# Hybrid decoder layer on eight cores: modulation rows by DRAM scratch and broadcast DMA instead of matmuls

## The chip, the cores and the metric

The kernel runs on all 8 cores of one Trainium2 chip. Each core runs the same program on its own share: one prompt sequence of 2048 tokens and 16 single-token samples. The cores do not talk to each other. The metric is the device time of the slowest core in microseconds (us).

A core has a matmul engine (TensorE, PE in the rows; its weight loads are PEld), a vector engine (DVE), a scalar engine (ACT), GpSimd (POOL) and a sync engine (SP) that only issues DMAs here. POOL issues DMAs too. The two issue on different DMA queues: POOL's is q0 ("software"), SP's is q1 ("hardware"). Both are worked off by the same 16 DMA engines of the core.

## The reference, cut to what matters

```python
mod = (silu(c) @ w_ada + b_ada).reshape(B, 6, D)     # six vectors of D = 1024 per sequence
shift_m, scale_m, gate_m, shift_f, scale_f, gate_f = mod
h = rmsnorm(x, g_mix) * (1 + scale_m) + shift_m
proj = h @ w_in                                      # retention heads and an RG-LRU block
...
x = x + gate_m * (concat(ret_out, lru_out) @ w_out)
h = rmsnorm(x, g_ffn) * (1 + scale_f) + shift_f
uc = causal_dwconv(h @ w_up_conv)                    # width 3 over time
x = x + gate_f * ((gelu(uc) * (h @ w_up_gate)) @ w_down)
y = rmsnorm(x, g_final)
```

The same layer runs for the prompt (2048 tokens of one sequence on each core) and for the samples (one token each, with states). The prompt's six modulation vectors are the same for all its tokens.

## The kernel before, in words

**Tiles and stages.** The prompt is 16 tiles of 128 tokens with tokens on partitions. The first stage is the mixer: a start, a hand-ordered piece for tiles 0 to 3, and then slots tau = 4 to 15 of some 18 us and more, one tile each. In slot tau PE does the projections of tile tau, retention of tile tau-1, the output projection (`pe_O`) of tile tau-5, and the transpose (`pe_x`) of the normed tile tau+4. The second stage is the feed-forward, four passes s = 0 to 3 of 512 tokens, each over 22 chunks m of the hidden width (16 up-projection matmuls a chunk) and then the down projection. From slot 12 on the normed tile tau+4 is one of the feed-forward's. In slots 11 to 14 a group g of samples is worked off (`pe_s_group`): its retention states, 1 MB, are loaded by SP (`sp_load_S` into `s_S`; the DMA rows print 0.5 KB for it), multiplied on PE, updated on DVE and stored.

**What sets the order.** The program of every engine is written out by hand, slot by slot. Engines meet only at semaphores: each PSUM bank has a `full` and a `free` one, each DMA destination its own. PE, ACT, DVE, POOL and SP each work strictly in their written order.

**Modulation vectors.** `pe_ada` multiplies silu(c) with a 512-column piece of `w_ada` (12 pieces hb, two for each vector; pieces 6 to 11 in slots 4 to 9), and DVE adds the bias. The result `modT[:, j, k, n]` has features on partitions: feature 128k+p of vector j lies at partition p, column k. Column n = 16 is the prompt. The normed tiles have tokens on partitions, so they need each vector as a row copied to all 128 partitions.

**How a row comes about before.** `pe_row` takes half a vector: four fp32 matmuls, each with one `modT` column broadcast to 128 columns against the identity (so 8 matmul records a half row in the trace), into a PSUM bank. `act_row` copies the bank to SBUF. A row is two halves. `gate_m` is made in slot 4 in banks 3 and 2; `sh_row` and `gs_row` of the feed-forward in slot 11, four halves through the one bank 5; `gate_f` in pass 0 after chunk m = 15, two halves through bank 5. (`gs_row` is g_ffn * (1 + scale_f), from `gsf`.) The mixer's own shift and scale rows, made at the start in the same way, are not touched.

**Buffers.** `gate_m`, `gate_f` and one rotary table lie in the same SBUF bytes. `sh_row` and `gs_row` of the feed-forward take the place of the mixer's, so they may be written only after tile 15 has been scaled (`hs` at 12) and shifted (`hh` at 12).

**Weights.** POOL loads them while buffers come free: `w_ada` pieces in the mixer (one reload in each of slots 4, 6, 7, 8 and 9, and piece 6 just before slot 4), then the up-projection weights in groups of four chunks, and the down projection. Chunks 16 to 19 (`wc4`, `wg4`) and 20, 21 (`wc5`, `wg5`) can be loaded only after the last x1 tiles have been stored, in pass 0.

Of the kernel before, what the change touches and what calls it, by code (L numbers as in the profile page):

```python
# [14 lines left out]
D = 1024  # L15
# [62 lines left out]
class Fills:  # L78
# [12 lines left out]
    def up(self, bank, *key):  # L91
# [8 lines left out]
       "d_w0", "d_w1", "d_w2", "d_w3", "d_wri", "d_wout"] + ["d_win%d" % j for j in range(6)]  # L100
    + ["d_acc0", "d_acc1", "d_x1st0", "d_x1st1", "d_xr0", "d_xr1", "d_xr2", "d_xr3", "d_x1r", "d_out", "d_outT", "d_S", "d_So"]
    + ["identb", "sp", "cst", "scT", "mods", "gsmh", "row", "sq", "rr", "hs", "he", "hh", "rs_in", "rs", "ret", "rot", "tg", "sqr",
       "scan", "hc", "cat", "xci", "xcb", "bnd", "gsf", "xm"]
    + ["s_sq", "s_lg", "s_red", "s_rs", "s_h", "s_xl", "s_qk", "s_xc", "s_qT", "s_qm", "s_krbf", "s_tg", "s_th", "s_la", "s_m", "s_hl", "s_vpe",
# [7 lines left out]
def declare(nc):  # L112
# [36 lines left out]
    dout("o_clsT", [128, 4, 3, NS])  # L149
    dout("o_cfsT", [128, NFF, 2, NS])  # L150
    d["x1_scr"] = nc.dram_tensor("x1_scr", [SEQ, D], F32, kind="Internal").ap()
    return d
# [320 lines left out]


def sp_slot(e, G, B, S, F, tau):
    if tau >= 12:
        sp_store_S(e, G, B, S, F, tau - 12)
    if tau + 5 < NT + 4:
        sp_load_x(e, G, B, S, tau + 5)
    if tau == 11:  # L480
        e.wait_ge(S["s_prod"], 1)
        sp_load_S(e, G, B, S, 0)
# [3 lines left out]
    if tau + 1 < NT:  # L486
        sp_load_tab(e, G, B, S, F, tau + 1)
    if 6 <= tau:
        sp_store_x1(e, G, B, S, tau - 6)
# [35 lines left out]
def sp_ffn(e, G, B, S, F):  # L525
    for s in range(NST):
        if s >= 1:
            sp_store_y(e, G, B, S, 4 * s - 1)
        if s + 1 < NST:
            sp_load_x(e, G, B, S, NT + 4 * s + 5)  # L530
        if s == 0:
            sp_sample_ffn(e, G, B, S, F)
            e.wait_ge(S["full7"], F.up("7", "swo"))
            e.wait_ge(S["d_outT"], 16 * 3)
            e.dma_start(out=B["gfin"][:], in_=G["row_g_final"].partition_broadcast(128)).then_inc(S["d_gfin"], 16)
# [336 lines left out]
def pe_bg(e, B, S, F, tau):  # L872

    if tau in ADA_SLOT:
        pe_ada(e, B, S, F, ADA_SLOT[tau])
    if tau == 4:
        for half in range(2):
            e.wait_ge(S["free5"], F.up("5", "ada", 4 + half))
            pe_row(e, B, S, F, "32"[half], ("gm", half), half, lambda k: B["modT"][:, 2, k, 16:17])
    if tau == 10:  # L880
# [10 lines left out]
        i.then_inc(S["full5"], 1)  # L891
    if tau == 11:
        for half in range(2):
            e.wait_ge(S["free5"], F.up("5", "ada", 6 + half))
            pe_row(e, B, S, F, "5", ("fsh", half), half, lambda k: B["modT"][:, 3, k, 16:17])
        e.wait_ge(S["gsf"], 1)
        for half in range(2):
            pe_row(e, B, S, F, "5", ("fgs", half), half, lambda k: B["gsf"][:, k:k + 1])

# [115 lines left out]
def pe_ffn_bg(e, B, S, F, s, m):  # L1015
    if (s, m) == (0, 15):
        for half in range(2):
            e.wait_ge(S["free5"], F.up("5", "ada", 10 + half))
            pe_row(e, B, S, F, "5", ("gf", half), half, lambda k: B["modT"][:, 5, k, 16:17])
    if (s, m) == (0, 8):  # L1020
# [246 lines left out]
def act_bg(e, B, S, F, tau, c):  # L1267
    if tau == 4:
        e.wait_ge(S["free01"], F.up("01", "qk", 3))
        for half in range(2):  # L1270
            act_row(e, B, S, F, "32"[half], "gm", half, B["gate_m"])
    if tau == 9:
# [10 lines left out]
    if tau == 12:  # L1283
# [4 lines left out]
        e.activation(B["s_m"][:], B["s_m"][:], AF.Sqrt, scale=-0.25, bias=B["quarter"][:, 0:1]).then_inc(S["s_m"], 1)  # L1288
    if tau == 11:
        e.wait_ge(S["hs"], NT - 4)  # L1290
        e.wait_ge(S["hh"], NT - 4)
        for half in range(2):
            act_row(e, B, S, F, "5", "fsh", half, B["sh_row"])
        for half in range(2):
            act_row(e, B, S, F, "5", "fgs", half, B["gs_row"])

# [78 lines left out]
def act_ffn_bg(e, B, S, F, s, m):  # L1375
    if (s, m) == (0, 15):
        for bank in out_banks(NT - 1):
            e.wait_ge(S["free" + bank], F.up(bank, "O", NT - 1))
        for half in range(2):
            act_row(e, B, S, F, "5", "gf", half, B["gate_f"])  # L1380
    if (s, m) == (0, 12):
# [69 lines left out]
def dve_scale(e, B, S, F, T):  # L1451

    if T == 4:
        e.wait_ge(S["free3"], F.up("3", "gs", 1))
    if T == NT:
        e.wait_ge(S["free5"], F.up("5", "fgs", 1))
    e.wait_ge(S["rr"], T + 1)
    x = xbuf(B, T)
    e.scalar_tensor_tensor(x[:], x[:], B["rstd"][:, T % 4:T % 4 + 1], B["gs_row"][:], ALU.mult, ALU.mult).then_inc(S["hs"], 1)  # L1459
# [106 lines left out]
def dve_x1(e, B, S, F, T, half):  # L1566
# [4 lines left out]
    if half == 0:  # L1571
        if T == 0:
            e.wait_ge(S["free2"], F.up("2", "gm", 1))
            e.wait_ge(S["full5"], F.up("5", "ada", 6))
# [217 lines left out]
def dve_ffn(e, B, S, F, c):  # L1792
    cfw = VFM["cfw"][0]
    for s in range(NST):
# [34 lines left out]
        for t in range(4):  # L1829
# [3 lines left out]
            for cb in range(2):  # L1833
# [6 lines left out]
                if T == 0 and cb == 0:  # L1840
                    e.wait_ge(S["free5"], F.up("5", "gf", 1))
                e.wait_ge(S["full" + bank], F.up(bank, "dn", n))
# [165 lines left out]
def pool_shift(e, B, S, F, T):  # L2008

    e.wait_ge(S["hs"], T - 3)  # L2010
    if T >= 5:
        e.wait_ge(S["full5"], F.up("5", "x", T - 1))
    e.tensor_tensor(B["h"][:], xbuf(B, T)[:], B["sh_row"][:], ALU.add).then_inc(S["hh"], 1)  # L2013

# [399 lines left out]
```

## Time and profile before

| | |
|---|---|
| median of 3 runs | 959.28 us (957.31 to 962.37) |
| the profiled execution's own time | 964.58 us |
| span of its slowest core (core 0) | 963.0 us; the other cores 946.0 to 961.7 us |
| mean granted TensorE clock, cores 0, 1, 6, 7 | 0.933 to 0.939 |
| mean granted TensorE clock, cores 2 to 5 | 0.958 to 0.962 |
| core 0: PE, DVE, ACT, POOL busy | 88%, 58%, 44%, 33% of the span |
| moved by DMA on core 0 | 108.94 MB |

The profile shows one execution on its slowest core. All times are in us from the start of that core's span unless they are marked ns. The granted clock is a share of full speed: 1.00 is 2.4 GHz, 0.50 is 1.2 GHz, and values between are means over a stretch. DMA sizes are those of the destination.

### The profile page before, as it was taken

How to read it: one execution, taken by the hardware profiler on the slowest of the kernel's cores; microseconds unless marked ns; L12 is line 12 of the kernel's file. 1: busy time of each engine (PE TensorE's matmuls, PEld its weight loads, DVE VectorE, ACT ScalarE, POOL GpSimd, SP SyncE). 2: the span in 40 equal slices, each digit the busy share in tenths (PEclk: the TensorE clock that was granted, in tenths of full speed). 3: DMA queues.
4: the chain of work that ended last, by engine and by line, in shares of the span. 5: the costliest groups of instructions: out<-in, count | busy, mean ns of one | idle time of the engine just before them, and what ended most of it. 6: DMA issues, size and time to landing. Idle time of an engine off the chain costs nothing.

```text
span 963.0 us, 16168 instructions; the slowest of 8 cores (946.0 to 963.0 us)
## 1 busy us (share of the span) xinstructions
PE 851.9 (88%) x5202; PEld 423.0 (44%) x5202; DVE 560.5 (58%) x986; ACT 420.5 (44%) x713; POOL 322.4 (33%) x427
## 2 busy tenths in 40 slices
PE   1387775999888889999999899999999999999996
PEld 1343333554444444444444464444444444444442
DVE  0274583699987676665454532576426763366643
ACT  3137454788676474564133312344324433243310
POOL 4123445587667554473114022111231103300000
PEclk9998897999999997788889979999999999999999
DMA  8999319288624454599999953310152002340002
GB/s 187 204 196 205 73 24 186 57 166 198 166 89 132 98 144 154 159 164 152 190 244 183 169 98 88 88 44 1 29 136 78 25 1 66 88 128 4 1 28 84
DMA packets 51906, 108.94 MB, mean 113 GB/s; under 512 B 10336, under 2 KB 20208, under 8 KB 50544
## 3 DMA queue, kind: packets, MB, share of 16 engines
q0 software_dynamic: 19920, 53.22, 34.6%
q1 hardware_dynamic: 31904, 54.68, 17.2%
q8 instruction: 44, 0.72, 0.3%
q14 instruction: 38, 0.31, 0.1%
HBM read 124.60 MB, written 21.82 MB: 152 GB/s over the span
## 4 chain that ended last, share of the span: by engine, by line
PE 68%; DVE 10%; DMA 7%; issue 7%; POOL 5%; ACT 2%; DVEq 0%; SPq 0%; POOLq 0%; ACTq 0%
PE ps L968 16%; PE ps L964 16%; PE ps L996 16%; PE ps L661 6%; DMA sb_wada<-w_ada 5%; PE ps L834 4%; PE ps L910 2%; PE ps L638 1%; PE ps L674 1%; POOL sb_h L2013 1%; PE ps L653 1%; DMA sb_s_S<-st_ret 1%; PE ps L1051 1%; DMA sb_xt<-xp 1%; DVE sb_xc L1559 1%
## 5 line engine op out<-in xcount | busy, mean ns | idle before, releaser
L968 PE MATMUL ps<-sb_hT,sb_wg 128*128 128x512 bf16 x704 | 172.1, 389 | 0.3 <-DVE sb_aT L1820 0.3
L964 PE MATMUL ps<-sb_hT,sb_wc 128*128 128x512 bf16 x704 | 172.2, 389 | 0.0
L1810 DVE SCALAR_TENSOR_TENSOR sb_ac<-ps,sb_vfm,sb_ac 128x511 f32<-128x511 f32 (+1 forms) x176 | 131.8, 749 | 55.5 <-ACT sb_ac L1318 38.5
L661 PE MATMUL ps<-sb_win,sb_hT 128*128 128x512 bf16 x512 | 129.1, 410 | 0.5
L968 PEld LDWEIGHTS ps<-sb_hT,sb_wg 128*128 128x128 bf16 x704 | 69.9, 100 | 88.3 <-issue 20.3
L964 PEld LDWEIGHTS ps<-sb_hT,sb_wc 128*128 128x128 bf16 x704 | 70.0, 100 | 85.6 <-issue 17.8
L996 PE MATMUL ps<-sb_wdn_hi,sb_aT 128*128 128x512 bf16 x448 | 103.4, 383 | 0.0
L1317 ACT ACTIVATE sb_ucar<-ps 128x2 f32<-128x2 f32 x88 | 15.2, 173 | 200.6 <-PE ps L964 200.6
L1844 DVE TENSOR_TENSOR sb_yt<-ps,sb_gate_f 128x512 f32<-128x512 f32 x32 | 21.8, 690 | 107.7 <-PE ps L996 62.6
L2013 POOL TENSOR_TENSOR sb_h<-sb_xt,sb_sh_row 128x1024 bf16<-128x1024 f32 x26 | 64.4, 2477 | 55.2 <-DVE sb_xt L1459 39.3
L661 PEld LDWEIGHTS ps<-sb_win,sb_hT 128*128 128x128 bf16 x512 | 51.8, 104 | 67.4 <-issue 26.6
L1318 ACT ACTIVATE sb_ac<-ps,sb_vfm 128x512 f32<-128x512 f32 x88 | 68.0, 773 | 0.0
L996 PEld LDWEIGHTS ps<-sb_wdn_hi,sb_aT 128*128 128x128 bf16 x448 | 44.3, 99 | 54.0 <-issue 2.4
L674 PE MATMUL ps<-sb_hT,sb_win 128*128 128x512 bf16 x256 | 63.5, 402 | 4.5 <-DVE sb_x1t L1577 3.5
L996 PE MATMUL ps<-sb_wdn_lo,sb_aT 128*128 128x512 bf16 x256 | 62.2, 387 | 0.5 <-DVE sb_s_xn L1880 0.5
L2267 POOL TENSOR_SCALAR sb_ms<-sb_ss 128x1 f32<-128x1 f32 x16 | 3.0, 188 | 174.2 <-ACT sb_junk L1372 148.7
L1820 DVE TENSOR_TENSOR sb_aT<-sb_ac,ps 128x512 bf16<-128x512 f32 x88 | 59.7, 678 | 1.6 <-ACT sb_ac L1324 1.6
L1324 ACT ACTIVATE sb_ac<-sb_ac 128x512 f32<-128x512 f32 x88 | 55.2, 628 | 5.9 <-DVE sb_ac L1810 5.9
L1117 ACT ACTIVATE sb_hT<-ps 128x1024 bf16<-128x1024 bf16 x32 | 32.7, 1022 | 45.2 <-PE ps L653 43.2
L1372 ACT ACTIVATE sb_junk<-sb_yt 128x1024 bf16<-128x1024 f32 x13 | 13.7, 1056 | 82.6 <-DMA sb_yt<-x_scr 48.2
L2003 POOL TENSOR_SCALAR sb_ms<-sb_ss 128x1 f32<-128x1 f32 x32 | 6.5, 204 | 122.2 <-ACT sb_aT L1111 68.6
L630 PE MATMUL ps<-sb_scT,sb_wada 128*128 128x17 bf16 x384 | 11.8, 173 | 35.6 <-DMA sb_wada<-w_ada 35.6
(286 smaller groups left out, 1323.3 us busy)
## 6 DMA issues: line engine op xcount, KB each, us to landing
sb_wada<-w_ada POOLq DMA_DIRECT2D x12, 1024.0 KB, 18.2
sb_tab<-c_rope SPq DMA_DIRECT2D x16, 512.0 KB, 9.3
sb_xt<-x_scr SPq DMA_DIRECT2D x16, 512.0 KB, 4.0
yp<-sb_yt SPq DMA_DIRECT2D x15, 512.0 KB, 4.9
sb_win<-w_in POOLq DMA_DIRECT2D x6, 1024.0 KB, 54.8
sb_x1t<-xp POOLq DMA_DIRECT2D x12, 512.0 KB, 6.8
x_scr<-sb_x1t SPq DMA_DIRECT2D x12, 512.0 KB, 5.3
sb_yt<-x_scr POOLq DMA_DIRECT2D x12, 512.0 KB, 5.7
```

Of the source, the lines that this page charges most:

```text
L661: i = e.matmul(ps, hT[:, kc, cols(T % 4)], B["win%d" % j][:, kc, :], start=kc == 0, stop=kc == 7)
L674: m = e.matmul(B["ps" + bank][:, :], B["win%d" % j][:, kc, cols(c)], hT[:, kc, :], start=kc == 0, stop=kc == 7)
L834: i = e.matmul(B["ps" + bank][:, :], lhsT, B["wout"][:, kc, cols(cb, 512)], start=kc == 0, stop=kc == 7)
L964: i = e.matmul(B["ps" + bu][:, :], wc[:, c, kc, :], B["hT0"][:, kc, :], start=kc == 0, stop=kc == 7)
L968: i = e.matmul(B["ps" + bg][:, :], wg[:, c, kc, :], B["hT0"][:, kc, :], start=kc == 0, stop=kc == 7)
L996: i = e.matmul(B["ps" + bank][:, :], B["aT"][:, m, cols(t)], wdn(B, m)[:, cols(cb, 512)], start=m == order[0], stop=m == order[-1])
L1117: e.activation(norm_out(B, T)[:, :, cols(T % 4)], B["ps" + bank][:, :].bitcast(BF16).rearrange("p (k t) -> p k t", k=8), AF.Copy).then_inc ...
L1318: e.activation(B["ac%d" % (m % 3)][:], B["ps" + bu][:, :], AF.Identity, bias=B["vfm"][:, cfb + m:cfb + m + 1], scale=B["vfm"][:, cfw + m * ...
L1324: e.activation(B["ac%d" % ((m - 1) % 3)][:], B["ac%d" % ((m - 1) % 3)][:], AF.Gelu_apprx_tanh).then_inc(S["u_gelu"], 1)
L1810: i = e.scalar_tensor_tensor(ac[:, sh:512], B["ps" + bu][:, 0:512 - sh], B["vfm"][:, o:o + 1], ac[:, sh:512], ALU.mult, ALU.add)
L1820: e.tensor_tensor(B["aT"][:, m - 1, :], B["ac%d" % ((m - 1) % 3)][:], B["ps" + bg][:, :], ALU.mult).then_inc(S["free" + bg], 1)
L2013: e.tensor_tensor(B["h"][:], xbuf(B, T)[:], B["sh_row"][:], ALU.add).then_inc(S["hh"], 1)
```

## The change

Eight half rows are taken out of PE and ACT. Instead SP stores each of the four vectors from `modT` (or `gsf`) to a DRAM scratch tensor `row_scr`, and later loads the row from there to all 128 partitions. A store moves 128 x 8 single elements of 4 bytes (feature 128k+p from partition p); a load reads one row of 4 KB for each of 128 partitions, 512 KB in all.

```diff
+    d["row_scr"] = nc.dram_tensor("row_scr", [4, D], F32, kind="Internal").ap()
...
+ROW_ADA = [5, 7, 9, 11]
+def sp_store_row(e, G, B, S, F, r):
+    if r >= 1:
+        e.wait_ge(S["d_row"], 16 * r)
+    if r == 2:
+        e.wait_ge(S["gsf"], 1)
+        src = B["gsf"][:]
+    else:
+        e.wait_ge(S["free5"], F.up("5", "ada", ROW_ADA[r]))
+        src = B["modT"][:, (2, 3, 4, 5)[r], :, 16]
+    e.dma_start(out=G["row_scr"][r].rearrange("(k p) -> p k", p=128), in_=src, allow_slow_non_contiguous=True).then_inc(S["d_row"], 16)
+def sp_load_row(e, G, B, S, r):
+    name, sem = (("gate_m", "d_gate"), ("sh_row", "d_frow"), ("gs_row", "d_frow"), ("gate_f", "d_gate"))[r]
+    e.wait_ge(S["d_row"], 16 * (4 if r == 3 else 3 if r else 1))
+    e.dma_start(out=B[name][:], in_=G["row_scr"][r].partition_broadcast(128)).then_inc(S[sem], 16)
...
 def sp_slot(e, G, B, S, F, tau):
...
         sp_load_x(e, G, B, S, tau + 5)
+    if tau == 4:
+        sp_store_row(e, G, B, S, F, 0)
+    if tau in (6, 8, 10):
+        sp_store_row(e, G, B, S, F, tau // 2 - 2)
     if tau == 11:
+        e.wait_ge(S["hs"], NT - 4)
+        e.wait_ge(S["hh"], NT - 4)
+        sp_load_row(e, G, B, S, 2)
+        sp_load_row(e, G, B, S, 1)
         e.wait_ge(S["s_prod"], 1)
         sp_load_S(e, G, B, S, 0)
...
         sp_load_tab(e, G, B, S, F, tau + 1)
+    if tau == 4:
+        e.wait_ge(S["free01"], F.up("01", "qk", 3))
+        sp_load_row(e, G, B, S, 0)
...
         if s == 0:
+            for bank in out_banks(NT - 1):
+                e.wait_ge(S["free" + bank], F.up(bank, "O", NT - 1))
+            sp_load_row(e, G, B, S, 3)
             sp_sample_ffn(e, G, B, S, F)
```

In `pe_bg`, `pe_ffn_bg`, `act_bg` and `act_ffn_bg` the calls of `pe_row` and `act_row` for these four rows are removed with their waits. On DVE four waits change from PSUM semaphores to `d_frow` and `d_gate`, and one wait on `d_frow` is added on POOL (`pool_shift` of tile 16):

```diff
     if T == NT:
-        e.wait_ge(S["free5"], F.up("5", "fgs", 1))
+        e.wait_ge(S["d_frow"], 32)
...
         if T == 0:
-            e.wait_ge(S["free2"], F.up("2", "gm", 1))
+            e.wait_ge(S["d_gate"], 16)
...
-                    e.wait_ge(S["free5"], F.up("5", "gf", 1))
+                    e.wait_ge(S["d_gate"], 32)
```

The rows below are the instruction order of an engine (line, operation, output and inputs, shape, and in brackets the semaphores waited for). Lines after the change are shifted by up to 37. First SP in slot 4 before, from the load of tile 8 (`xt`, one buffer) to that of tile 10:

```order
L467 DMA sb_xt<-xp 128x1024 [waits hh]
L452 DMA sb_tab<-c_rope 128x1024 [waits free01]
L467 DMA sb_xt<-xp 128x1024 [waits hh]
L452 DMA sb_tab<-c_rope 128x1024 [waits free01]
L467 DMA sb_xt<-xp 128x1024 [waits hh]
```

and the same stretch after, from the load of tile 9:

```order
L468 DMA sb_xt<-xp 128x1024 [waits hh]
L489 DMA row_scr<-sb_modT 128x8x1 [waits free5]
L453 DMA sb_tab<-c_rope 128x1024 [waits free01]
L495 DMA sb_gate_m<-row_scr 128x1024 [waits free01,d_row]
L468 DMA sb_xt<-xp 128x1024 [waits hh]
```

The store has come between the loads of tile 9 and of table 5, and the load of `gate_m` behind the table, with a wait of SP for the store to land.

SP in slot 11 before, from the store of x1 tile 4: tile 16 is loaded for the feed-forward, then the first group of sample states, then table 12.

```order
L472 DMA x_scr<-sb_x1t_175 128x1024 [waits d_acc0]
L467 DMA sb_xt<-x_scr 128x1024 [waits hh,d_x1st0]
L522 DMA sb_s_S<-st_ret 128x16x128 [waits s_prod]
L452 DMA sb_tab<-c_rope 128x1024 [waits free01]
L472 DMA x_scr<-sb_x1t_177 128x1024 [waits d_acc1]
```

After, from the load of tile 16:

```order
L468 DMA sb_xt<-x_scr 128x1024 [waits hh,d_x1st0]
L495 DMA sb_gs_row<-row_scr 128x1024 [waits hs,hh,d_row]
L495 DMA sb_sh_row<-row_scr 128x1024 [waits d_row]
L556 DMA sb_s_S<-st_ret 128x16x128 [waits s_prod]
L453 DMA sb_tab<-c_rope 128x1024 [waits free01]
L473 DMA x_scr<-sb_x1t_177 128x1024 [waits d_acc1]
```

The two row loads stand between tile 16 and the sample states.

PE at the end of slot 11 before (`pe_retT`, the rows, `pe_scores`, `pe_s_group`):

```order
L834 MATMUL ps<-sb_wout,sb_catl_164 128x512 x4
L820 MATMUL ps<-sb_identb,sb_ret_144 128x128 x4
L638 MATMUL ps<-sb_ident,sb_modT 128x128 x8
L638 MATMUL ps<-sb_ident,sb_gsf 128x128 x8
L792 MATMUL ps<-sb_qkT_163 128x128 x4
L910 MATMUL ps<-sb_s_S,sb_s_QM 16x128 x16
L917 MATMUL ps<-sb_s_vg,sb_s_krbf 128x512 x4
```

and after:

```order
L871 MATMUL ps<-sb_wout,sb_catl_164 128x512 x4
L857 MATMUL ps<-sb_identb,sb_ret_144 128x128 x4
L829 MATMUL ps<-sb_qkT_163 128x128 x4
L936 MATMUL ps<-sb_s_S,sb_s_QM 16x128 x16
L943 MATMUL ps<-sb_s_vg,sb_s_krbf 128x512 x4
```

Only the row matmuls are gone; what PE does next there is the scores of tile 11 and then the sample group, which reads `s_S`.

## Rows read from the trace of the kernel before

**Rows 1.** Page: busy time of the engines, and the chain by engine.

```profile
PE 851.9 (88%) x5202; PEld 423.0 (44%) x5202; DVE 560.5 (58%) x986; ACT 420.5 (44%) x713; POOL 322.4 (33%) x427
...
PE 68%; DVE 10%; DMA 7%; issue 7%; POOL 5%; ACT 2%; DVEq 0%; SPq 0%; POOLq 0%; ACTq 0%
```

**Rows 2.** Stretches of core 0: length, busy (x instructions), granted clock, DMA share, GB/s.

```profile
360.00:516.00 156.00, 152.17 (x739) 69.98 (x737) 92.63 (x170) 66.06 (x113) 64.09 (x80) 0.80 0.87 179
...
610.00:963.00 353.00, 343.77 (x1641) 157.47 (x1638) 197.66 (x323) 121.44 (x248) 49.03 (x69) 0.99 0.19 52
```

**Rows 3.** Timeline of slot 4's end: start, length, instruction, idle before it.

```profile
166.23 1.01 PE L630 MATMUL ps<-sb_scT,sb_wada 128*128 128x17 bf16 x32 [4.83 <-DMA sb_wada<-w_ada]
167.09 3.64 PE L638 MATMUL ps<-sb_ident,sb_modT 128*128 128x128 f32 x16
...
170.57 0.39 PE L792 MATMUL ps<-sb_qkT 128*128 128x128 bf16 x4
...
172.03 0.38 PE L684 MATMUL ps<-sb_xcb,sb_wr 128*128 128x512 bf16 x1 [1.08 <-DVE sb_modT L1447]
```

**Rows 4.** Stretches of slot 4, columns as in rows 2.

```profile
161.00:166.20 5.20, 0.40 (x4) 0.14 (x2) 0.00 (x0) 1.63 (x3) 2.17 (x4) 0.50 1.07 230
166.20:170.40 4.20, 4.17 (x47) 4.20 (x48) 0.00 (x0) 0.60 (x1) 0.00 (x0) 0.50 0.95 177
```

**Rows 5.** Timeline of slot 11's end, SP's issues and PE.

```profile
299.78 0.33 SPq L467 DMA_DIRECT2D sb_xt<-x_scr  x1
...
300.32 0.80 SPq L522 DMA_DIRECT2D sb_s_S<-st_ret  x1
...
308.01 1.13 PE L638 MATMUL ps<-sb_ident,sb_modT 128*128 128x128 f32 x8
...
314.88 0.39 PE L792 MATMUL ps<-sb_qkT 128*128 128x128 bf16 x4
...
315.88 3.65 PE L910 MATMUL ps<-sb_s_S,sb_s_QM 128*16 128x128 f32 x32 [0.61 <-ACT sb_gs_row L1100]
```

**Rows 6.** DMA issues from 300.0 to 301.1: engine, count, KB, us to landing.

```profile
sb_xt<-x_scr SPq DMA_DIRECT2D x1, 512.0 KB, 5.4
sb_s_S<-st_ret SPq DMA_DIRECT2D x1, 0.5 KB, 8.4
```

**Rows 7.** Chain of waits in slot 12: start, length, what.

```profile
332.99 9.56 DMA sb_s_S<-st_ret
```

**Rows 8.** SP's issues from 549 to 560, then their landings.

```profile
550.16 7.95 SPq L578 DMA_DIRECT2D o_cfsT<-sb_f_cs  x1
558.26 1.43 SPq L535 DMA_DIRECT2D sb_gfin<-row_g_final  x1
...
sb_gfin<-row_g_final SPq DMA_DIRECT2D x1, 512.0 KB, 5.9
...
o_cfsT<-sb_f_cs SPq DMA_DIRECT2D x1, 176.0 KB, 11.8
```

**Rows 9.** Core 6, the same sample matmuls at a mixed clock.

```profile
311.73 4.46 PE L910 MATMUL ps<-sb_s_S,sb_s_QM 128*16 128x128 f32 x32 [0.41 <-ACT sb_gs_row L1100]
```

**Rows 10.** Timeline of pass 0: POOL's issue of `wg5`, PE from chunk 15's end.

```profile
513.26 0.79 POOL L2188 DMA_DIRECT2D sb_wg<-w_upg  x1
...
520.01 1.05 PE L638 MATMUL ps<-sb_ident,sb_modT 128*128 128x128 f32 x8
...
522.87 1.89 PE L964 MATMUL ps<-sb_hT,sb_wc 128*128 128x512 bf16 x8
...
537.23 1.89 PE L964 MATMUL ps<-sb_hT,sb_wc 128*128 128x512 bf16 x8
```

**Rows 11.** DMA of 500 to 560: queue shares, and that issue's landing.

```profile
q0 software_dynamic: 4260, 8.30, 88.7%
q1 hardware_dynamic: 5487, 2.23, 14.8%
...
sb_wg<-w_upg POOLq DMA_DIRECT2D x1, 512.0 KB, 21.7
```

## What the change should do to the time

> **What bounds the kernel now.** I read the page first: PE is busy 88% of the span and makes up 68% of the chain that ended last [rows 1]. ACT, which the change also relieves, has 2% of that chain, so the eight removed copies count only where PE waits for them. Then the stretches. After 610 PE is busy 344 of 353 us at almost full clock [rows 2]: nothing there is touched, so the time after equals what is gained or lost by 610. From 360 to 516 PE is busy 152 of 156 us at a granted clock of 0.80 while the DMA engines are 0.87 busy [rows 2]: there both PE and the weight loads are near their limit, and a gain on PE holds only as far as the weights come earlier too. Last I went to the timeline at the three places where the rows are made, and to what PE needs next at each. The question everywhere is the same: PE had to make the row, but while it did, something it needs next was landing.
>
> The sum is made against core 0 of the profiled execution, whose own time is 964.58 us, 5.3 us above the median of 959.28; I carry the difference over to the median.
>
> **Slot 4, `gate_m`.** What goes: PE ran the two half rows from 167.09 and reached the scores at 170.57 [rows 3]. The piece of `w_ada` before them takes 1.01 from 166.23, so without the rows the scores start at 167.24: 3.3 us earlier. What follows the scores (the mask on DVE, the bias add, then PE's gate matmuls at 172.03 [rows 3]) is a short chain that starts from them and moves along, and so do the tile loads, which wait for POOL's shift, which waits for DVE. Two things take some back. First the clock: PE idled before 166.2 and got 0.50 from 161 to 170.4 [rows 4]. The rows filled that slow stretch; without them the next projection starts at about 169.3 and runs 1.1 us of it at half speed, which costs 0.5 us. Second the DMA: PE waited 4.83 us for a `w_ada` piece [rows 3] with the DMA engines at 1.07 [rows 4], and the new store of 1,024 single elements joins the queues in just that time. The trace has no store of 4 bytes. Its nearest is `o_cfsT`, 2,816 runs of 64 bytes: the second such store landed 11.8 us after issue [rows 8], so 1,024 runs take at most 11.8 x 1024/2816 = 4.3 us. From below it is 0, since the store stands behind tile 9 and ahead of a rotary table on SP's own queue, and so mostly pushes back the table, which is not needed for another slot. The bytes are few, and of the price measured for `o_cfsT` part was queueing; I take 0.4. The row load waits for the store, so it comes after the `w_ada` piece. Term: 3.3 - 0.5 - 0.4 = 2.4 us (from -1.5 to 2.8).
>
> A rule of the Trainium skill speaks against this store. By its page DMA: Bandwidth & Descriptors, Rules for kernel authors, a strided last dimension becomes one descriptor per element. By that rule each store is 1,024 descriptors, 64 to an engine, and if each cost what `o_cfsT` paid, the term would be 3.3 - 0.5 - 4.3 = -1.5 us in place of 2.4. No run so far shows such a store; what slow stores would do here is the second rival.
>
> **Slots 6, 8 and 10.** The other three stores stand behind the tile load and ahead of a rotary table on SP's queue. The table is used at the next slot's start, later than 4.3 us of delay could reach, and DVE's wait for the row's data comes a slot or more later. I count them at nothing; if the cover were gone, each would cost at most that 4.3.
>
> **Slot 11, `sh_row` and `gs_row`.** What goes: PE and ACT took turns through the one bank, four halves with PE at 308.01 first and the scores only at 314.88, so 6.9 us [rows 5]. PE's next need after the scores is the first group of sample states, at 315.88 [rows 5]. Before, those states were long there: issued at 300.32 and landed 8.4 later, at 308.7 [rows 5, 6], while PE was busy with the rows. Without the rows PE would want them at 308.01 + 1.0 = 309.0. But now the two row loads stand between tile 16 and the states on SP's queue, and they must be served first. Their price is not in the trace, so bounds. Tile 16 landed at 299.78 + 5.4 = 305.2 and the 1 MB of states behind it at 308.7 [rows 5, 6]: 3.5 us, so 1.8 for 512 KB. The one broadcast of a 4 KB row in the trace, `gfin`, landed at 558.26 + 5.9 = 564.2, the store ahead of it on the queue at 550.16 + 11.8 = 562.0 [rows 8]: 2.2 us. At most a row holds the queue for the whole 5.9 of `gfin`. I take 2.2, since it is the same transfer. Two rows make the states land at 313.1, and PE's sample matmuls start at 313.3 in place of 315.88: 2.6 earlier. PE now idles for some 4 us in front of them, where before it was idle for 0.8 at a time. On core 6 the same 32 matmuls, at a mixed clock, took 4.46 us in place of 3.65 [rows 9, 5], so I charge 0.8. The term is 2.6 - 0.8 = 1.8 us, from 3.4 (1.8 a row, no clock loss) to -5.4 (5.9 a row). It is carried on in full: behind the sample matmuls hang DVE's state update, POOL's masks for the next group and then its shift of tile 16, and with that SP's next load of states, which is 9.56 us of the chain in slot 12 [rows 7].
>
> What is queued behind the new waits in this slot: on SP, nothing waits longer, since the load of tile 16 already waits for `hh` at 12. Table 12 and the store of an x1 tile land some 4.4 us later, both needed more than 10 us after. DVE's and POOL's new wait for `d_frow` is in slot 12, after 324, and the rows land by about 310.
>
> **Pass 0, `gate_f`.** What goes: 522.87 - 520.01 = 2.9 us of PE [rows 10]. What PE meets earlier then: the weights of chunks 20 and 21. The last, `wg5`, was issued at 513.26 and took 21.7 [rows 10, 11], landing at 535.0, and PE reached chunk 20 at 537.23 [rows 10], so there are only 2.3 us to gain, before anything is added. And `gate_f`, 512 KB, is loaded by SP in this very stretch, in which POOL's queue alone takes 88.7% of the DMA engines and SP's 14.8% on top [rows 11]. It delays `wg5` by between 0 and the 5.9 of `gfin`; with the 1.8 that 512 KB took above, 0.5 is left of the 2.3. Term: 0.5 us (from 2.3 to -3.6).
>
> **The sum.** 2.4 + 1.8 + 0.5 = 4.7 us of 964.58, or 0.49%; from the median, 954.5 us. That is on the edge of what a measurement of this kernel can tell from no change (about 0.5%, or 4.8 us). Of the 13 us of PE time that the rows took from 167 to 523, a good third stays.
>
> **The rivals.**
> (1) All of it stays: the broadcasts are hidden, because they overlap tile 16 and the states on the 16 engines, and `wg5` is not held up. Then slot 4 gives 2.8, slot 11 3.4 to 6.7 (6.9 less 0.2 where the states land as before), pass 0 2.3: about 10 us, 949.5. For it speaks that 1 MB of states landed only 3.5 us behind tile 16; against it that DMAs of one queue landed in their order here, so that the rows come before the states [rows 5, 6, 8].
> (2) The element stores are slow: 4.3 us taken from slot 4 leaves -1.5 there, and the sum is 1.8 + 0.5 - 1.5 = 0.8 us: 958.5. For it speaks that the `w_ada` piece is all that PE waits for there, with the DMA engines full [rows 3, 4]; against it, that the 11.8 us of `o_cfsT` hold its queueing too [rows 8].
> (3) The broadcasts are slow, on the other side. If one row holds SP's queue for 5.9 us, the states land at 308.7 + 11.8 = 320.5, PE starts them 4.6 later than before plus 0.8 for the clock, and `wg5` is late by 3.6. With 2.4 from slot 4: 5.4 + 3.6 - 2.4 = 6.6 us slower, 965.9. It decides from about 3.6 us a row in slot 11, where the slack of 315.88 - 308.7 = 7.2 us is used up. All 128 partitions read one 4 KB row of DRAM, and no row tells how well that scales while other queues are full; against it stands the 2.2 above.
>
> **How the numbers follow.** The forecast has a chance of 0.50, with its own range of 951.5 to 957.5 (1.1 us a row more or less in slot 11, 0.5 either way in pass 0, and the spread between cores). Rival 1 has 0.20, rival 2 0.18, rival 3 0.12. The range for 8 in 10 reaches from 949 to 961: down to rival 1, up past rival 2 and half way to rival 3. The border for faster by over 0.5% is 954.5, the forecast itself: half of its chance and a little more goes to faster, and with rival 1 that makes 0.47. Slower by over 0.5% is most of rival 3: 0.10. The rest, 0.43, is within 0.5%.
>
> **What the new profile would show.** In slot 4: the scores right behind the `w_ada` piece, and that piece's wait near 5 us (at 9 it is rival 2). In slot 11: PE waiting for `s_S` for some 4 us in front of the sample matmuls (near 0: rival 1; over 10: rival 3), the two row loads landing some 2 us apart, and the states 4 to 5 us later after their issue than the 8.4 before. In pass 0: PE waiting one or two us for `wg` at chunk 20. From 610 on the same 353 us. What would make all this wrong is a change in the stretch of granted clock 0.80, which costs more than any term here and which I hold fixed.

## The result: the changed kernel is 2% slower

The changed kernel took 981.23 us (median of 4 runs, 978.66 to 983.05), the kernel before on the same chip 958.91 us (957.31 to 962.37). The ratio is 1.0203, with a 95% interval from 1.0169 to 1.0238: about 20 us slower, where 4.7 us faster was forecast. It lies outside the range, and past the rival on the slow side (965.9). Medians here include executions that something on the chip disturbed; ratios and intervals leave these out, and for padded_64 below too few others were left for an interval.

The page of the profiled execution, of its slowest core (core 1, span 977.1 us), begins so:

```profile
PE 831.2 (85%) x5138; PEld 410.3 (42%) x5138; DVE 557.7 (57%) x986; ACT 415.8 (43%) x705; POOL 321.8 (33%) x427
...
PE 56%; DMA 20%; DVE 8%; issue 6%; POOL 6%; ACT 2%; SPq 1%; DVEq 0%; POOLq 0%; ACTq 0%
PE ps L1022 14%; PE ps L990 14%; PE ps L994 14%; DMA sb_tab<-c_rope 5%; PE ps L698 4%; DMA sb_xt<-xp 3%; DMA sb_s_S<-st_ret 3%; PE ps L871 3%; DMA sb_xr<-xp 2%; DMA sb_wada<-w_ada 2%; POOL sb_h L2021 2%; PE ps L936 1%; DMA sb_wg<-w_upg 1%; 
```

PE is busy 831.2 us in place of the 851.9 of [rows 1], with 64 instructions fewer, as it should be, and yet its share of the chain fell from 68% to 56%, while that of DMA rose from 7% to 20%. Two names stand out: the rotary tables (`sb_tab`), whose delay the forecast had counted as covered, and the prompt tiles (`sb_xt`), for which it had no delay at all.

The stretches of core 1, columns as in [rows 2]:

```profile
145.00:175.00 30.00, 14.61 (x142) 8.55 (x142) 9.88 (x27) 10.50 (x20) 12.33 (x23) 0.69 0.99 122
175.00:305.00 130.00, 107.07 (x740) 53.82 (x739) 96.51 (x184) 84.98 (x119) 77.43 (x88) 0.91 0.76 123
360.00:516.00 156.00, 145.57 (x834) 71.83 (x832) 105.91 (x196) 78.25 (x130) 68.00 (x83) 0.96 0.84 178
624.00:977.00 353.00, 342.67 (x1635) 156.91 (x1633) 196.54 (x322) 120.94 (x247) 47.85 (x67) 0.99 0.18 52
```

and the first two of them on core 1 before:

```profile
145.00:175.00 30.00, 21.90 (x171) 13.73 (x169) 11.32 (x29) 14.32 (x23) 12.60 (x17) 0.77 0.80 147
175.00:305.00 130.00, 117.65 (x854) 61.66 (x852) 118.69 (x221) 99.79 (x147) 96.85 (x118) 0.99 0.59 138
```

The last 353 us have nearly the PE time of before [rows 2], 342.67 us and 343.77: the loss is all before 624. From 175 to 305, most of slots 5 to 10, PE is busy 107 of 130 us, before 117.65. From 145 to 175 the DMA engines are 0.99 busy and move only 122 GB/s; before, they moved 147 at 0.80, and in [rows 4] 177 and 230 at 0.95 and 1.07: busy, but with little to show for it. That is the first sign of what is wrong.

Now slot 4 on core 1. SP's issues (start, length, instruction):

```profile
154.07 0.33 SPq L468 DMA_DIRECT2D sb_xt<-xp  x1
154.49 0.40 SPq L489 DMA_DIRECT2D row_scr<-sb_modT  x1
154.97 6.08 SPq L453 DMA_DIRECT2D sb_tab<-c_rope  x1
184.86 0.33 SPq L495 DMA_DIRECT2D sb_gate_m<-row_scr  x1
185.28 0.38 SPq L468 DMA_DIRECT2D sb_xt<-xp  x1
190.42 0.33 SPq L453 DMA_DIRECT2D sb_tab<-c_rope  x1
```

and when the first three landed (KB, us after issue; the store has no time there):

```profile
sb_xt<-xp SPq DMA_DIRECT2D x1, 512.0 KB, 15.7
sb_tab<-c_rope SPq DMA_DIRECT2D x1, 512.0 KB, 32.8
row_scr<-sb_modT SPq DMA_DIRECT2D x1, 4.0 KB
```

The same two loads of core 1 before took 8.4 and 11.5:

```profile
sb_xt<-xp SPq DMA_DIRECT2D x1, 512.0 KB, 8.4
sb_tab<-c_rope SPq DMA_DIRECT2D x1, 512.0 KB, 11.5
```

SP came to the load of `gate_m`, which waits for the store, only at 184.86, so the store of 4 KB took up to 30 us. Table 5, behind it, landed at 187.8 (154.97 + 32.8). What waited for it (the last bracket is the idle time before, and what ended it):

```profile
171.95 1.00 PE L667 MATMUL ps<-sb_scT,sb_wada 128*128 128x17 bf16 x32 [8.70 <-DMA sb_wada<-w_ada]
...
187.93 1.22 DVE L1502 TENSOR_TENSOR sb_m<-ps,sb_tab 128x1024 f32<-128x1024 f32 x1 [12.42 <-DMA sb_tab<-c_rope]
...
190.71 5.12 PE L698 MATMUL ps<-sb_win,sb_hT 128*128 128x512 bf16 x16 [4.84 <-DVE sb_m L1504]
```

PE's wait for the piece of `w_ada` grew from 3.62 us on core 1 before to 8.70, the sign that the forecast had set for its second rival; then DVE stood 12.42 us for the table and PE behind DVE. The DMAs in the chain of core 1 between 140 and 340 (start, length, what) show that it went on so:

```profile
154.97 32.80 DMA sb_tab<-c_rope
...
211.72 19.28 DMA sb_tab<-c_rope
...
251.77 17.95 DMA sb_xt<-xp
...
324.22 10.66 DMA sb_s_S<-st_ret
```

The two in the middle are loads issued next to the stores of slots 6 and 8. The last is the load of the sample states in slot 11, of the kind that [rows 7] shows for slot 12.

To compare kernels by stage, this table holds when PE begins something, as a mean over the eight cores of one execution, in us against before. I worked it out from the starts in the traces. "Scores 5" are those of tile 5, which PE makes at the end of slot 5; "samples" are the first sample matmuls in slot 11, "chunks" those of pass 0.

| kernel | scores 5 | scores 6 | scores 8 | scores 10 | samples | chunk 0 | chunk 16 | pass 1 |
|---|---|---|---|---|---|---|---|---|
| before, us | 186.7 | 204.3 | 240.1 | 285.2 | 313.9 | 428.6 | 514.4 | 599.9 |
| after | +5.5 | +8.4 | +15.9 | +17.8 | +14.6 | +12.9 | +12.6 | +13.8 |
| stores_only | +9.7 | +10.5 | +24.0 | +25.0 | +24.9 | +22.9 | +20.3 | +21.6 |
| one_store | +9.3 | +9.3 | +9.7 | +9.8 | +9.9 | +7.1 | +4.3 | +6.5 |
| gate_m_by_matmul | -0.8 | +0.1 | +10.6 | +12.6 | +10.5 | +9.0 | +8.4 | +8.0 |
| stores_moved_back | +1.0 | +3.9 | +15.7 | +21.5 | +19.1 | +22.1 | +25.9 | +27.0 |
| own_neighbours | +12.2 | +15.8 | +26.8 | +30.1 | +27.1 | +25.2 | +26.3 | +27.3 |
| loads_only | -1.7 | -1.7 | -1.9 | -1.8 | -6.6 | -8.2 | -8.1 | -7.4 |
| dense_stores | -1.9 | -1.9 | -2.0 | -1.9 | -6.9 | -7.8 | -6.8 | -6.6 |
| padded_elements | -2.6 | -2.6 | -2.8 | -2.6 | -7.3 | -8.6 | -8.8 | -7.7 |
| padded_64 | -1.7 | -1.6 | -1.6 | -1.6 | -5.2 | -6.8 | -6.6 | -5.6 |
| transposed_rows | -2.1 | -2.1 | -2.3 | -1.6 | -5.9 | -8.9 | -7.1 | -7.3 |
| states_first | -1.7 | -1.7 | -1.8 | -1.3 | -8.0 | -10.8 | -8.6 | -8.6 |
| gate_f_late | -1.7 | -1.7 | -1.9 | -1.2 | -8.1 | -11.2 | -13.3 | -12.2 |

### The profile page after: what moved, and what is told of

Its sections match the earlier page's. It is cut to its first block, busy times and chain, and to the rows that moved or that the text cites. A ratio compares the mean times of both kernels' runs of the same rounds, so it can differ in the third digit from the quotient of the medians.

```text
span 977.1 us, 16029 instructions; the slowest of 8 cores (961.0 to 977.1 us)
## 1 busy us (share of the span) xinstructions
PE 831.2 (85%) x5138; PEld 410.3 (42%) x5138; DVE 557.7 (57%) x986; ACT 415.8 (43%) x705; POOL 321.8 (33%) x427
## 4 chain that ended last, share of the span: by engine, by line
PE 56%; DMA 20%; DVE 8%; issue 6%; POOL 6%; ACT 2%; SPq 1%; DVEq 0%; POOLq 0%; ACTq 0%
PE ps L1022 14%; PE ps L990 14%; PE ps L994 14%; DMA sb_tab<-c_rope 5%; PE ps L698 4%; DMA sb_xt<-xp 3%; DMA sb_s_S<-st_ret 3%; PE ps L871 3%; DMA sb_xr<-xp 2%; DMA sb_wada<-w_ada 2%; POOL sb_h L2021 2%; PE ps L936 1%; DMA sb_wg<-w_upg 1%; PE ps L711 1%; DMA x_scr<-sb_xr 1%
## 5 line engine op out<-in xcount | busy, mean ns | idle before, releaser
L990 PE MATMUL ps<-sb_hT,sb_wc 128*128 128x512 bf16 x704 | 168.0, 382 | 14.6 <-DMA sb_wg<-w_upg 14.6
L994 PE MATMUL ps<-sb_hT,sb_wg 128*128 128x512 bf16 x704 | 166.9, 380 | 0.0
L698 PE MATMUL ps<-sb_win,sb_hT 128*128 128x512 bf16 x512 | 132.0, 417 | 6.9 <-DVE sb_m L1504 6.7
L990 PEld LDWEIGHTS ps<-sb_hT,sb_wc 128*128 128x128 bf16 x704 | 68.9, 99 | 97.5 <-issue 16.7
L1328 ACT ACTIVATE sb_ucar<-ps 128x2 f32<-128x2 f32 x88 | 15.2, 173 | 204.5 <-PE ps L990 204.5
## 6 DMA issues: line engine op xcount, KB each, us to landing
sb_tab<-c_rope SPq DMA_DIRECT2D x16, 512.0 KB, 12.9
```

What stands on the lines that cost most here:

```text
L698: i = e.matmul(ps, hT[:, kc, cols(T % 4)], B["win%d" % j][:, kc, :], start=kc == 0, stop=kc == 7)
L990: i = e.matmul(B["ps" + bu][:, :], wc[:, c, kc, :], B["hT0"][:, kc, :], start=kc == 0, stop=kc == 7)
L994: i = e.matmul(B["ps" + bg][:, :], wg[:, c, kc, :], B["hT0"][:, kc, :], start=kc == 0, stop=kc == 7)
```

## The experiments

Three theories: the single elements of the stores (E), SP's own wait for the store in slot 4 (W), the four broadcast loads (L).

**Stores of 32-byte runs.**

```diff
-        src = B["modT"][:, (2, 3, 4, 5)[r], :, 16]
-    e.dma_start(out=G["row_scr"][r].rearrange("(k p) -> p k", p=128), in_=src, ...)
+        src = B["modT"][:, (2, 3, 4, 5)[r], 0, 0:8]
+    e.dma_start(out=G["row_scr"][r].rearrange("(p k) -> p k", k=8), in_=src)
```

> The changed kernel, but each store moves 128 runs of 32 contiguous bytes in place of 1,024 single elements (eight neighbouring numbers of each partition, so the rows hold other values than the vectors; waits, queues and loads are those of the change). Theory E (the single elements hold SP's queue and the tables and tiles behind them): 951 to 958 us, a store landing 3 to 6 us after issue, PE without its waits of 4 to 7 us in slots 5 to 11. Theory W (SP's own wait for a store in slot 4, however long the store is, puts tile 10 late): 968 to 981. Theory L (the four broadcast loads of 512 KB): 975 to 982.

Measured: ratio 0.9974 (0.9941 to 1.0007), median 960.79 us beside 963.27 of the kernel before, so by its time a little above the 951 to 958 of E. The wait of SP and the loads were all there, and the loss was gone. Slot 4 of core 1, KB and us to landing:

```profile
sb_tab<-c_rope SPq DMA_DIRECT2D x1, 512.0 KB, 12.8
row_scr<-sb_modT SPq DMA_DIRECT2D x1, 4.0 KB, 10.5
```

The store still landed later than expected, at the head of a full stretch, but the table stayed near its 11.5 of before. W and L fall as causes of the loss.

**No stores at all.**

```diff
-    if tau == 4:
-        sp_store_row(e, G, B, S, F, 0)
-    if tau in (6, 8, 10):
-        sp_store_row(e, G, B, S, F, tau // 2 - 2)
...
-    e.wait_ge(S["d_row"], 16 * (4 if r == 3 else 3 if r else 1))
-    ... in_=G["row_scr"][r].partition_broadcast(128)
+    ... in_=G["row_g_final"].partition_broadcast(128)
```

> The changed kernel without the four stores and the waits for them: the row loads stand where they stood and read the final norm's gain, so the rows hold other values. Theory E: 950 to 957 us. Theory W: 950 to 957 too. Theory L: 973 to 982, since all loads are still there. If it is at 950 the forecast's terms for PE hold; if it is at 958 or more, PE's relief is worth nothing even without stores.

Measured: 0.9966 (0.9941 to 0.9991), 3.3 us of the 963.27 beside it: faster, but by less than E had asked of this run (950 to 957 us; it took 959.55). This is what the relief of PE is worth with the broadcasts where the change put them.

**Before, with the stores.**

```diff
+    if tau == 4:
+        sp_store_row(e, G, B, S, F, 0)
+    if tau in (6, 8, 10):
+        sp_store_row(e, G, B, S, F, tau // 2 - 2)
```

> The kernel before, with all its row matmuls and copies, plus the four single-element stores at the change's places on SP's queue; nothing reads what they store, and SP waits for none in slot 4. Theory E: 975 to 990 us, the store in slot 4 some 20 us from issue to landing and PE waiting several us in each of slots 5 to 11. Theory W: 958 to 962. Theory L: 958 to 962.

Measured: 1.0237 (1.0176 to 1.0299). The stores alone, which nobody reads, do the whole harm and a little more, since here PE still makes the rows. The chain of its core 1 has tables and tiles in it as the changed kernel's has, and a piece of `w_ada` too, which POOL's queue loads:

```profile
152.45 35.97 DMA sb_tab<-c_rope
...
209.93 21.31 DMA sb_xt<-xp
...
252.85 17.69 DMA sb_wada<-w_ada
```

**`gate_m` as before, three stores left.**

```diff
+    if tau == 4:
+        for half in range(2):
+            pe_row(e, B, S, F, "32"[half], ("gm", half), half, lambda k: B["modT"][:, 2, k, 16:17])
...
-    if tau == 4:
-        sp_store_row(e, G, B, S, F, 0)
```

> The changed kernel with gate_m made as before, by matmuls in slot 4; the other three rows go by DRAM, with their stores in slots 6, 8 and 10. Theory E: the three stores that are left still cost, 965 to 978 us. Theory W: nothing waits in slot 4 now, so 954 to 960. Theory L: three of four loads are left, 972 to 980.

Measured: 1.0135 (1.0094 to 1.0176). In the table nothing is lost by scores 6, 10.6 us by scores 8 and 12.6 by scores 10. So the three stores cost, as E says, but not alike: nearly all of it falls in slots 7 and 8, behind the store of slot 6 and with that of slot 8 under way, and only 2.0 us in slots 9 and 10. The time alone would also fit L; dense_stores, which has all four loads, rules that out.

So it was E; but what of the elements costs? Their number, their place on the queue, or that they lie side by side?

**Each element on its own 512 bytes.**

```diff
-    d["row_scr"] = nc.dram_tensor("row_scr", [4, D], F32, kind="Internal").ap()
+    d["row_scr"] = nc.dram_tensor("row_scr", [4, D, 128], F32, kind="Internal").ap()
...
-    e.dma_start(out=G["row_scr"][r].rearrange("(k p) -> p k", p=128), in_=src, ...)
+    e.dma_start(out=G["row_scr"][r].rearrange("(k p) w -> p k w", p=128)[:, :, 0], in_=src, ...)
```

> The changed kernel, but each stored element lies on its own 512 bytes of the scratch; the loads read the final norm's gain, so the rows hold other values. The number of elements, queues and waits stay. Theory N (it is the number of single elements that costs): 2.0% slower than before, as the change, 978 to 986 us. Theory A (neighbouring 4-byte writes to the same few addresses hold each other up): like the 32-byte stores, 0.3% faster than before, 953 to 960 us; half way, 966 to 974, if both count.

Measured: 0.9911 (0.9879 to 0.9943), on the fast side of what theory A gave: just as many elements, and none of the loss. Core 1, slots 4 and 6, KB and us to landing:

```profile
sb_xt<-xp SPq DMA_DIRECT2D x1, 512.0 KB, 8.8
sb_tab<-c_rope SPq DMA_DIRECT2D x1, 512.0 KB, 16.9
row_scr<-sb_modT SPq DMA_DIRECT2D x1, 4.0 KB, 16.5
...
sb_xt<-xp SPq DMA_DIRECT2D x1, 512.0 KB, 6.0
sb_tab<-c_rope SPq DMA_DIRECT2D x1, 512.0 KB, 7.8
row_scr<-sb_modT SPq DMA_DIRECT2D x1, 4.0 KB, 7.3
```

In slot 4 the store takes 6 us longer than with 32-byte runs, and the table lands 4.1 later (16.9 and 12.8); PE loses nothing by it. In slot 6 the tile and the table land in 6.0 and 7.8, where the changed kernel's chain has 19.28.

**64 bytes apart.**

```diff
-    d["row_scr"] = nc.dram_tensor("row_scr", [4, D, 128], F32, kind="Internal").ap()
+    d["row_scr"] = nc.dram_tensor("row_scr", [4, D, 16], F32, kind="Internal").ap()
```

> As padded_elements, but the stored elements lie 64 bytes apart in place of 512 (64 KB in all for a row); the rows hold the final norm's gain. If only writes that share the same few bytes hold each other up (up to 64): like padded_elements, 0.3 to 1.2% faster than before, 952 to 960 us. If what counts is how near they lie in DRAM beyond that: slower than before, 965 to 985.

Measured: median 961.63 us beside 962.42, with no interval. Its profiled execution (slowest core 957.5 us) has none of the delay in the table above. The store of slot 4, on core 1:

```profile
row_scr<-sb_modT SPq DMA_DIRECT2D x1, 4.0 KB, 16.8
```

Over the eight cores it lands 14.0 to 20.2 us after issue, with 512 bytes to each element 15.2 to 19.8. So in this execution 64 bytes apart is enough; the time, without an interval, adds little.

**The same 4 KB in another order.**

```diff
-    out=G["row_scr"][r].rearrange("(k p) -> p k", p=128)
+    out=G["row_scr"][r].rearrange("(p k) -> p k", k=8)
```

> The changed kernel with 1,024 single elements of 4 bytes for each row into the same 4 KB, but in another order: element (p, k) goes to place 8p+k, so the eight that share 32 bytes come from one partition, one behind the other, and not from eight partitions (the rows are permuted; the third row's source is another strided column). Theory P (it is writes of different partitions to the same bytes, under way at once on different DMA engines, that collide): 0 to 1% faster than before, 952 to 961 us. Theory S (any 4-byte writes to the same few bytes or the same 4 KB collide): 1.5 to 2.5% slower, 972 to 988.

Measured: 1.0339 (1.0271 to 1.0406), the slowest of all, and slower than either theory gave. Elements of 4 bytes side by side cost, whether their neighbours come from other partitions or from the same. Against the 32-byte runs, which went to the same places, the difference in what is written is that each run was a single piece; that the elements are gathered from a strided column costs nothing, since padded_elements reads the same one. Its chain on core 1:

```profile
152.31 41.67 DMA sb_tab<-c_rope
...
218.68 22.72 DMA sb_tab<-c_rope
...
262.20 14.29 DMA sb_xt<-xp
...
278.99 26.75 DMA sb_wada<-w_ada
```

The last row is on POOL's queue, which holds none of these stores; the same piece of `w_ada` landed 8.2 us after issue on core 1 before.

**Other places on SP's queue.**

```diff
     if 6 <= tau:
         sp_store_x1(e, G, B, S, tau - 6)
+    if tau == 4:
+        sp_store_row(e, G, B, S, F, 0)
+    if tau in (6, 8, 10):
+        sp_store_row(e, G, B, S, F, tau // 2 - 2)
```

> The changed kernel with other places on SP's queue: each store comes last in its slot, behind the table and the store of the x1 tile, and gate_m is loaded in slot 5 behind tile 10, so that no table of the same slot stands behind a store. Theory Q (what stands behind a store on SP's queue is late): most of the 20 us is gone, 955 to 966 us. Theory D (the elements slow all DMA traffic of the core wherever they stand on the queue): 975 to 985 us.

Measured: 1.0192 (1.0161 to 1.0223), the loss of the change. By scores 5 only 1.0 us is lost, by scores 10 21.5: with the table ahead of the store it is another load that comes late. Where the stores stand on the queue moves the harm and does not lessen it.

**Only the store of slot 4.**

```diff
-    if tau in (6, 8, 10):
-        sp_store_row(e, G, B, S, F, tau // 2 - 2)
```

> The kernel before, with all its row matmuls, plus only the store of slot 4. If each store costs about the same, a quarter of the 2.4% that four stores cost: 0.4 to 0.8% slower, 962 to 967 us. If one late table or tile starts a delay that the slots behind it can't make up, 1.2 to 2.4% slower, 970 to 982. If PE's wait for w_ada hides it, 958 to 961.

Measured: 1.0077 (1.0046 to 1.0108). Core 1, the first two DMAs behind tile 9:

```profile
sb_tab<-c_rope SPq DMA_DIRECT2D x1, 512.0 KB, 32.4
row_scr<-sb_modT SPq DMA_DIRECT2D x1, 4.0 KB, 29.6
```

Here the trace gives the store's own time: 29.6 us, and 21.2 to 33.7 over the eight cores. By scores 5 it costs 9.3 us; the slots behind add little to that (9.8 by scores 10), and by pass 1 it is 6.5. The loss is a sum over the stores, not one delay that feeds itself.

**Contiguous stores of the vectors.** One small matmul against the identity makes 8 rows of 128 from the columns of `gate_m`; two more in slot 10 make the other three vectors' rows.

```diff
+        e.matmul(B["ps3"][0:8, 0:128], B["modT"][:, 2, :, 16], B["ident"][:], start=True, stop=True)
...
+        e.dma_start(out=G["row_scr"][0].rearrange("(k p) -> k p", p=128), in_=B["rowT"][0:8, 0:128])
```

> The changed kernel with contiguous stores of the right numbers: one small matmul against the identity turns the columns into 8 rows of 128 in slot 4 (ahead of w_ada's piece) and, for the three others, 32 rows with two matmuls in slot 10 in the bank of the sample queries; ACT or DVE copies them, and SP stores runs of 512 bytes (8 in slot 4, 32 in slot 10). Loads as in the change. If the single elements are the whole loss: 0.2 to 0.6% faster than before, 953 to 958 us, as with the 32-byte stores. If a store through DRAM costs as such: 965 or more.

Measured: 0.9949 (0.9914 to 0.9984). The way through DRAM is good when its stores are runs of 512 bytes.

**States ahead of the rows.**

```diff
+        sp_load_S(e, G, B, S, 0)
         sp_load_row(e, G, B, S, 4)
         sp_load_row(e, G, B, S, 1)
-        sp_load_S(e, G, B, S, 0)
```

> transposed_rows with SP's order in slot 11 turned: the sample states are loaded ahead of gs_row and sh_row. If the two broadcasts hold the states up, as the forecast had it: PE's sample matmuls 2 to 4 us earlier, and the time 2 to 4 us (0.2 to 0.4%) better than transposed_rows, 0.6 to 0.9% faster than before, 950 to 955 us. If the rows are then late for tile 16's scale in slot 12, or what hangs behind the states is bounded by something else, the same as transposed_rows, 0.3 to 0.6% faster than before.

Measured: 0.9943 (0.9913 to 0.9973): no better in time, though the mechanism is there. The first sample matmuls of transposed_rows, on cores 0 and 1:

```profile
310.28 5.32 PE L937 MATMUL ps<-sb_s_S,sb_s_QM 128*16 128x128 f32 x32 [3.06 <-DMA sb_s_S<-st_ret]
...
303.95 3.65 PE L937 MATMUL ps<-sb_s_S,sb_s_QM 128*16 128x128 f32 x32 [3.44 <-DMA sb_s_S<-st_ret]
```

Behind waits of about the same length core 0 was granted 0.68 of the clock (5.32 us in place of 3.65) and core 1 all of it. In states_first, core 1 has no wait:

```profile
310.83 3.67 PE L938 MATMUL ps<-sb_s_S,sb_s_QM 128*16 128x128 f32 x32
```

The samples start 2.1 us earlier by the table and chunk 0 1.9, but by chunk 16 only 1.5 are left.

**`gate_f` out of the full stretch.**

```diff
-            sp_load_row(e, G, B, S, 3)
             sp_sample_ffn(e, G, B, S, F)
...
+    e.wait_ge(S["d_u5"], 32)
+    sp_load_row(e, G, B, S, 3)
```

> states_first with gate_f loaded only once the last up-projection weights have landed, out of the stretch in which POOL's queue fills the DMA engines. If gate_f's 512 KB hold up the weights of chunks 16 to 21 (the forecast's third term): PE reaches chunk 16 and 20 one to three us earlier after chunk 0 than in states_first, and the time is 0.1 to 0.3% better, 0.6 to 0.9% faster than before. If those weights are late for another reason (the last x1 tiles' loads and stores ahead of them): the distance from chunk 0 to chunk 16 stays at 88 us and the time is that of states_first, 0.4 to 0.7% faster than before.

Measured: 0.9892 (0.9863 to 0.9920), 951.99 us beside 962.61: the best of all, and faster than both kernels. From chunk 15 to chunk 16 PE needs 14.7 us (mean of eight cores) in place of 19.0. DMA issues of core 1 from 465 to 503, us to landing, first in states_first:

```profile
x_scr<-sb_xr SPq DMA_DIRECT2D x4, 512.0 KB, 10.5
...
sb_wg<-w_upg POOLq DMA_DIRECT2D x4, 256.0 KB, 16.7
...
sb_gate_f<-row_scr SPq DMA_DIRECT2D x1, 512.0 KB, 19.9
```

then in gate_f_late:

```profile
x_scr<-sb_xr SPq DMA_DIRECT2D x4, 512.0 KB, 9.7
...
sb_wg<-w_upg POOLq DMA_DIRECT2D x4, 256.0 KB, 12.8
```

Without `gate_f` among them the weights of chunks 16 to 19 land 3.9 us sooner after issue. The broadcast took 19.9 us in this stretch, and without it the weights that PE waits for come sooner.

## Why the prediction was wrong

**The step that failed** is the price of the element stores: 0.4 us (at most 4.3) in slot 4, and nothing in slots 6, 8 and 10. Measured by scores 5, the store of slot 4 alone costs 9.3 us (one_store). The other three cost 12.6 us by scores 10 in gate_m_by_matmul and 15.3 in stores_only (25.0 - 9.7). Of these, 10.5 and 13.5 us fall in slots 7 and 8, behind the store of slot 6 and with that of slot 8 under way, and only 2.0 and 1.0 in slots 9 and 10: what such a store costs differs by slot, but the forecast had nothing for any of the three. Three choices made that step:
- The price came from `o_cfsT`, whose second store landed 11.8 us after issue with 2,816 runs of 64 bytes [rows 8], taken per run. But each of its runs has 64 bytes for itself. In the profiled execution of padded_64, elements that have 64 bytes each to themselves don't slow the kernel; by own_neighbours, those side by side do. The row was of another kind than the new operation, and its 4.3 us was no upper bound. The store of slot 4 took 29.6 us on core 1 of one_store.
- The store was charged only for what stands behind it on its queue. The chains show tables and tiles of later slots and, in own_neighbours, `w_ada` on POOL's queue; stores_moved_back shows that another place does not help.
- "Used later than 4.3 us of delay could reach" was the cover of slots 6, 8 and 10. The reckoning of cover was sound for 4.3, not for tables that land 32.8, 19.3 and 20.8 us after issue behind the stores of slots 4, 6 and 8 of core 1, where before they took 11.5, 7.8 and 7.4.

The second rival saw slow element stores as the danger and named its sign, a wait near 9 for the `w_ada` piece; it was 8.70. But it used the same bound, and so came out at 958.5. By the Trainium skill, DMA: Bandwidth & Descriptors, Rules for kernel authors, a strided last dimension becomes one descriptor per element. The trace agrees: of the packets (the pieces that the DMA engines move) from 155 to 185 of core 1, 1,104 are under 512 bytes in one_store, where from 151 to 175 before 80 are: 1,024 more. The many descriptors do show: 16.5 us to landing for padded elements, 10.5 for the 32-byte runs. They cost the kernel nothing by themselves. The same page, Specifications, says that a transfer under 512 bytes is done as read-modify-write. That could make neighbours wait for each other; no run here shows the inside of it, and size alone does not decide, since the 32-byte runs and the padded elements are below 512 bytes too.

**The other terms** can be read from loads_only, which has no stores. Slot 4: 3.8 us by the scores of tile 4 (forecast 3.3) and 1.7 by those of tile 5 (forecast 2.4): the clock took back more, as the next projection took 5.03 us on core 1 in place of 3.61, where the forecast had 0.5 more. Slot 11: the sample matmuls come another 4.8 us earlier (6.6 - 1.8; forecast 2.6), with the waits for `s_S` that were foreseen, but the states landed 10.3 us after issue on core 1, not 4 to 5 later than 8.4; the row loads landed 1.4 to 2.0 us apart (in transposed_rows), in place of the 2.2 taken. A wait of some 3 us cost clock on one core and none on another (1.7 us and 0; forecast 0.8). Pass 0: nothing is gained between chunk 0 and chunk 16 (forecast 0.5), since PE comes earlier and waits longer for the weights, at chunk 16 already and not at chunk 20; gate_f_late puts the price of `gate_f` at some 4 us, of bounds from 0 to 5.9. In all pass 1 starts 7.4 us earlier as a mean over the cores, and the slowest core's time falls by 3.3, where the sum of 4.7 lies between. That it does is in part luck: slot 11 gave more than its term, the other two less.

**The clock.** The forecast held fixed the granted clock of 0.80 from 360 to 516 [rows 2]. There it was 0.79 to 0.81 on cores 0, 1, 6 and 7 and 0.93 to 0.95 on the others; after the change it was 0.95 to 0.97 on all eight. So chunks 0 to 15 ran faster on the cores that had been held back (68.8 us as a mean over the eight, before 75.5), and it was worth little: PE then waited at chunk 16 for weights that hang behind the last x1 tiles' stores, and from chunk 15 to 16 it took 16.7 us in place of 10.2. Why it rose the runs don't settle. Nor do they separate it from the last gain: in all six executions of gate_f_late every core's mean clock is 0.951 or more, in half of those of the kernel before beside it two cores are at 0.93 to 0.94.

**What stays open:** what neighbouring elements do to each other inside the DMA, and whether the stores of other cores have a part in the delay. For the second, one trace speaks. On core 0 of one_store the only store landed 23.7 us after its issue at 149.34, at 173.0, earlier than on six of the other cores. Table 6 was loaded after that, from 176.67, with nothing else moving from 178.5 to 182.5, and took 11.2 us; before, the same load took 3.6. The store, that load, its stretch, and the load before:

```profile
row_scr<-sb_modT SPq DMA_DIRECT2D x1, 4.0 KB, 23.7
...
sb_tab<-c_rope SPq DMA_DIRECT2D x1, 512.0 KB, 11.2
...
178.50:182.50 4.00, 4.00 (x22) 1.87 (x21) 3.69 (x8) 1.25 (x4) 2.06 (x4) 0.78 1.24 14
...
sb_tab<-c_rope SPq DMA_DIRECT2D x1, 512.0 KB, 3.6
```

Full DMA engines and 14 GB/s, on a core whose own store is done: the harm outlasts the store or comes from elsewhere. The same load took 7.3 and 6.9 on cores 3 and 4, whose stores had also landed. On the other five it began at 189.3 or later, when all eight stores had landed by their own cores' times, and took 3.5 to 5.3; before, it took 3.6 to 3.8 on every core. That fits the stores of other cores, and would explain slow loads in slots without a store of their own. It is not shown: each core's times count from its own start, and a kernel in which only some cores store was not tried.

## What to carry to other kernels

Look at the addresses that a DMA writes, not only at its bytes and descriptors: four stores of 4 KB in single 4-byte elements side by side cost 2.4% here (stores_only), the same elements 512 bytes apart, or the same 4 KB in 32-byte runs, nothing. Turn a column into rows on an engine first (one small matmul here) and store contiguous runs. A price may be carried from one transfer to another only if it has the same piece size and the same neighbours, and a broadcast that isn't needed yet belongs behind the weights that are.

## What was not expected of the hardware

A store of 4 KB took 29.6 us to land (one_store). With such a store under way the DMA engines were 0.99 busy at 122 GB/s (after), and a load on another queue took 26.75 us in place of 8.2 (own_neighbours, before). A core whose own store had landed still got 14 GB/s with its DMA engines full (one_store, core 0). A broadcast of 512 KB, 5.9 us at [rows 8], took 19.9 in the full stretch, and the weights of another queue landed 3.9 sooner without it.
